# A seventh weight slot and another load order in the experts, signal spectra first in the long convolution, identity products in PE's waits

## The chip, the cores and the metric

One core of one Trainium2 chip runs the whole program. The metric is the device time of one execution in microseconds (us); every number below is of that kind or comes from one profiled execution.

## What is computed

A model of two layers on 528 tokens (16 meta tokens, then 512), width 1024, all in fp32. The first layer mixes by attention, the second by a convolution; both end in a mixture of experts. Cut to what the change touches:

```python
for layer in range(2):
    h = h + mixer[layer](rmsnorm(h, norm_mix[layer]))       # layer 0: attention, layer 1: below
    h = h + hierarchical_moe(rmsnorm(h, norm_ffn[layer]))
out = rmsnorm(h, norm_final)[:, 16:]

def hyena_conformer_mixer(y):                # layer 1
    v, g0, g1, a, g = split(y @ w_in)        # v, g0, g1 through a short depthwise convolution
    z = v
    for o in range(2):                       # filters: two sine layers, decay, both directions
        z = gate[o] * (irfft(rfft(z, 2T) * rfft(filter[o])) + z * bias[o])
    c = silu(layernorm(depthwise_conv31(a * sigmoid(g))))
    return concat([z, c]) @ w_out

def hierarchical_moe(x):                     # 4 groups of 8 experts, hidden 256
    # the best group of each token, in it the 2 best experts; gates e_gate
    out += (silu(x @ w1[e]) * (x @ w3[e]) * e_gate) @ w2[e]      # over 32 experts
```

## The kernel before, in words

Every engine has its own program; the order is written by hand, semaphores tie the engines together, and each stage is a block that all engines enter and leave together. Stages: input norm, attention (0 to 310 us), its output product with the first expert norm (`out_phase`), routing and experts of layer 0 (`route_phase`, `expert_phase`), their combination with the next norm (`combine_phase`), the input product of layer 1 with its short convolutions (the block at L1757), the long convolution (the block at L1937), its output product (L2306), routing and experts of layer 1, and the last combination.

**Experts.** Each of the 32 experts of a layer takes one tile of 64 token rows; experts with more tokens get extra tiles at the end, whose number is known only at run time (layer 0 had none here, layer 1 had two). Weights come in three parts: w1 and w3 (1 MB each, `load_w13`, L427 and L428) and w2 (1 MB, `load_w2`, L431). They go through a ring of RING = 6 slots: four are filled in the stage ahead, two in routing (`ring.fill`), and then SP, whose queue is in order, does for e = 6 to 31: wait until the hidden products of expert e - 6 are done (`s_ab`), load w1 and w3, wait until its output product is done (`s_y`), load w2. PE's loop (L724 and L725 hidden products, L734 turns the hidden rows, L716 turns the next pair's token rows, L742 and L743 output products) runs one expert behind with the output. Token rows come by pairs of experts: POOL gathers 128 rows from the stored, normed rows (`gather`, L455) into one of XBUF = 3 buffers, the third of which is the first tile of `xn` (called `rows` in the profile). That buffer is free only when POOL's scatters of rows for extra tiles (L789, two for each tile of tokens) have landed, so the third gather waits for them. POOL also sends every expert's result to DRAM (L800).

**Routing.** DVE works out the choices of each token in a long chain of small operations, with PE's counts and lists in between (L504 to L520, L633). PE waits for `s_M` (choices), `s_mine` (ranks) and then, before it turns the first pair, for the first gather.

**Combination.** DVE adds each tile's two gathered rows to the residual `h` (L988), norms them (L187), PE turns them (L197), ACT and DVE copy them out.

**Long convolution** (block at L1937). PE's order before: channel sums of `cc` (L1952), filters of t = 0 (L1980), turned signal (L1994), channel sums of the squares, filters of t = 1, then the second half of the output product, `conformer_out` (L1960, eight jobs of 8 matmul records), with the last filters between its jobs, then the filter spectra (L2023 to L2041), the signal spectra (L2059, L2065) in three groups, and filters of the second order between four inverse transforms (L2080). The second order repeats spectra and inverses. DVE folds filters (L2203, L2210, L2212, with POOL's L2166), multiplies spectra (L2229 to L2234) and unfolds (L2254 to L2260). A fold waits for POOL's sum of the fold before it (`s_fs`).

## Time and profile before

| | us |
|---|---|
| median of 3 runs | 1438.93 (1437.62 to 1441.92) |
| the profiled execution | 1447.65 |
| its span, first to last instruction | 1445.5 |
| PE busy in it | 1190.9 (82%) |
| routing and experts of layer 0 | 388 to 662 |
| combination of layer 0 | 662 to 694 |
| long convolution | 851 to 1080 |
| routing and experts of layer 1 | 1121 to 1418 |

A line of the profile names the engine, the line of the kernel, what is written and read, how often, and how long. "x8" of a fp32 product are four matmuls of two records each. The weights and all stores of SP share one hardware queue; POOL's indirect transfers have another.

### The profile page before, as it was taken

To read this page: it belongs to the slowest core of one execution; us is meant where nothing else is said; L and a number is where in the kernel's file an instruction comes from. 1 tells how busy PE (TensorE), PEld (TensorE's weight loads), DVE (VectorE), ACT (ScalarE), POOL (GpSimd) and SP (SyncE) were. 2 spreads that over 40 slices of the span, in tenths; PEclk is the share of its full clock that TensorE was granted. 3 is DMA by queue.
4 is the path that set the end of the run, shared out by engine and by line. 5 is a ranking of instruction groups with operands and counts; after the bars stand their busy time and mean duration, and the time that the engine had idled before them with its cause. 6 is when DMAs were issued, how large, how long until landed. Compare 5 with 4: busy or idle time off the path is not lost. (4 is left out here: it accounts for less than half of the span.)

```text
span 1445.5 us, 16249 instructions
## 1 busy us (share of the span) xinstructions
PE 1190.9 (82%) x6394; PEld 764.2 (53%) x6394; DVE 561.7 (39%) x1062; ACT 270.5 (19%) x510; POOL 215.4 (15%) x264
## 2 busy tenths in 40 slices
PE   6999888779779998772899987978889689977770
PEld 5784566445445555441688863334355445544530
DVE  2401486542321211114468986068153412211114
ACT  3000455421111111002221132200202101110001
POOL 1110120200042121113000002022010322211102
PEclk9999899889879999996799998989999699999995
DMA  7300039536268999975322310000029789999955
GB/s 264 108 15 0 12 98 318 187 145 254 115 249 344 418 418 417 419 326 201 108 73 73 113 63 0 0 0 1 1 84 384 268 337 418 418 417 418 405 201 197
DMA packets 73593, 299.48 MB, mean 207 GB/s; under 512 B 30013, under 2 KB 30525, under 8 KB 47208
## 3 DMA queue, kind: packets, MB, share of 16 engines
q1 hardware_dynamic: 58728, 272.36, 48.8%
q0 software_dynamic: 14464, 25.49, 4.9%
q8 instruction: 55, 0.90, 0.3%
q10 hardware_dynamic: 320, 0.52, 0.2%
q14 instruction: 26, 0.21, 0.0%
HBM read 291.27 MB, written 48.96 MB: 235 GB/s over the span
## 5 line engine op out<-in xcount | busy, mean ns | idle before, releaser
L724 PE MATMUL ps<-m_w,m_xgT 128*64 128x256 f32 x1056 | 250.3, 392 | 47.4 <-DMA m_w<-in_moe_w 43.1
L725 PE MATMUL ps<-m_w,m_xgT 128*64 128x256 f32 x1056 | 251.0, 393 | 0.0
L724 PEld LDWEIGHTS ps<-m_w,m_xgT 128*64 128x64 f32 x1056 | 147.0, 142 | 144.3 <-issue 86.4
L1804 PE MATMUL ps<-yT_c,c_w 128*128 128x264 f32 x640 | 148.0, 396 | 0.6 <-PEq L957 0.6
L725 PEld LDWEIGHTS ps<-m_w,m_xgT 128*64 128x64 f32 x1056 | 147.2, 142 | 0.0
L742 PE MATMUL ps<-m_w,m_hT 128*64 128x512 f32 x264 | 129.1, 612 | 16.9 <-issue 15.5
L1804 PEld LDWEIGHTS ps<-yT_c,c_w 128*128 128x128 f32 x640 | 125.0, 196 | 23.7 <-issue 1.8
L743 PE MATMUL ps<-m_w,m_hT 128*64 128x512 f32 x264 | 130.2, 617 | 0.0
L800 POOL DMA_INDIRECT ys_rows<-rows,m_y_rows x64 | 63.6, 994 | 368.1 <-DVE rows L772 367.5
L768 DVE COPY m_hT<-ps 128x128 f32<-128x128 f32 x66 | 19.2, 291 | 249.2 <-PE ps L734 249.2
L772 DVE COPY rows<-ps 128x512 f32<-128x512 f32 x66 | 45.7, 692 | 146.6 <-PE ps L743 146.6
L755 ACT ACTIVATE m_sg<-ps 64x256 f32<-64x256 f32 x66 | 24.8, 375 | 389.0 <-PE ps L725 389.0
L1852 DVE SCALAR_TENSOR_TENSOR cc<-glu,cf_w,cc 128x528 f32<-128x528 f32 x120 | 82.6, 761 | 0.0
L1122 PE MATMUL ps<-yT_a,a_w 128*128 128x264 f32 (+2 forms) x352 | 80.4, 392 | 0.6 <-PEq L253 0.6
L1122 PEld LDWEIGHTS ps<-yT_a,a_w 128*128 128x128 f32 x352 | 67.9, 193 | 12.7 <-issue 1.1
L742 PEld LDWEIGHTS ps<-m_w,m_hT 128*64 128x64 f32 x264 | 31.3, 138 | 61.6 <-issue 58.5
L342 PE MATMUL ps<-qkT,mT 128*128 128x512 f32 x128 | 58.2, 609 | 3.8 <-DVE h L368 3.8
L176 ACT ACTIVATE rows<-h 128x1024 f32<-128x1024 f32 (+1 forms) x23 | 24.3, 1055 | 170.3 <-DVE h L2340 74.6
L197 PE MATMUL ps<-ident,rows 128*128 128x128 f32 (+1 forms) x80 | 16.6, 377 | 41.5 <-DVE rows L187 41.5
L751 ACT COPY m_xgT<-ps 128x1024 f32<-128x1024 f32 (+1 forms) x34 | 33.6, 987 | 87.1 <-PE ps L716 81.6
L2080 PE MATMUL ps<-idft,product 128*128 128x265 f32 x160 | 38.3, 398 | 3.9 <-DVE product L2234 3.9
L342 PEld LDWEIGHTS ps<-qkT,mT 128*128 128x128 f32 x128 | 24.3, 196 | 32.4 <-issue 27.6
(343 smaller groups left out, 1679.5 us busy)
## 6 DMA issues: line engine op xcount, KB each, us to landing
m_w<-in_moe_w SPq DMA_DIRECT2D x198, 1024.0 KB, 24.6
ys_rows<-in_zeros SPq DMA_DIRECT2D x24, 512.0 KB, 23.5
c_w<-in_wc SPq DMA_DIRECT2D x20, 512.0 KB, 3.5
a_w<-in_wa SPq DMA_DIRECT2D x13, 512.0 KB, 5.2
xs_rows<-in_zeros SPq DMA_DIRECT2D x8, 512.0 KB, 7.7
qkT<-in_a_w_out SPq DMA_DIRECT2D x8, 512.0 KB, 23.6
xt_rows<-rows SPq DMA_DIRECT2D x8, 512.0 KB, 3.1
h<-in_x SPq DMA_DIRECT2D x4, 512.0 KB, 5.8
```

The source lines that it names most:

```text
L342: last = pe.matmul(ps[:, j % OUT_BANKS, :], x[:, k, cols(i - 1)], w, start=k == 0, stop=k == KC - 1)
L724: pe.matmul(ps[C, bank, 0:HID], x[:, c, :], w1[r][:, c, :], start=c == 0, stop=c == KC - 1)
L725: last = pe.matmul(ps[UP, bank, 0:HID], x[:, c, :], w3[r][:, c, :], start=c == 0, stop=c == KC - 1)
L742: pe.matmul(ps[C, 5, :], hT[:, c, :], w2[r][:, c, 0:512], start=c == 0, stop=c == 1)
L743: last = pe.matmul(ps[UP, 5, :], hT[:, c, :], w2[r][:, c, 512:D], start=c == 0, stop=c == 1)
L751: act.copy(xgT[:, n % 2, :, columns], xT_banks[:, :, columns]).then_inc(s_txc, 1)
L772: dve.tensor_copy(yb[:, u, :], ps[:, 5, :]).then_inc(s_yd, 1)
L800: pool.indirect_dma_start(ys_halves, bass.IndirectOffsetOnAxis(idy[:, e:e + 1], 0), yb[:, e % 2, :], None, bounds_check=2 * SLOTS - 1, oob ...
L1122: last = pe.matmul(ps[:, 2 * s + n, 0:at.stop - at.start], wr[:, w, c, :], yT[:, c, at], start=c == 0, stop=c == KC - 1)
L1804: last = pe.matmul(ps[:, 2 * s + n, 0:HT], wr[:, j % R, c, :], yT[:, c, n * HT:(n + 1) * HT], start=c == 0, stop=c == KC - 1)
L1852: ins = dve.scalar_tensor_tensor(out=cc[:, c, :], in0=x, scalar=cw[:, c, k:k + 1], in1=cc[:, c, :], op0=ALU.mult, op1=ALU.add)
L2080: last = pe.matmul(ps[:, 4 + 2 * (c % 2) + g, 0:FL], product[:, 2 * m + g, c * P:(c + 1) * P], idft[:, 2 * m + g, :], start=m == 0, stop=m ...
```

## The change

Five parts. (1) The ring gets a seventh slot that lies in the residual `h` (tiles 0 to 3, for w1 and w3) and in the first two tiles of `xn` (w2). For that the residual is stored to DRAM behind each stored tile of normed rows and loaded back behind the last weights. Only two buffers of token rows stay, both of their own. (2) SP's order is now: w1 and w3 of expert e, then w2 of expert e - 1. The first w2 of the new slot waits until the extra rows are scattered. (3) POOL does the scatters of tiles 0 to 3 after the third gather. (4) In the long convolution the signal spectra of bins 0 and 1 come ahead of the filter spectra, and the whole conformer part moves behind the signal spectra of the second order, its jobs between the inverses. (5) `keep_busy` puts products of the identity, whose result nobody reads, in front of waits of PE: 5, 1 and 3 in each routing, 8 and then 2 for each further tile in the combination of layer 0.

```diff
-RING, EARLY = 6, 4
-PAIRS, XBUF = NE // 2, 3
+RING, EARLY = 7, 4
+PAIRS, XBUF = NE // 2, 2
...
                 sp.dma_start(xt[P * t:P * t + rows_of(t), :], xn[0:rows_of(t), t, :]).then_inc(s_xt, 16)
+                if t < NT - 1:
+                    sp.dma_start(kept[P * t:P * t + P, :], h[:, t, :]).then_inc(s_kept, 16)
...
+        def keep_busy(pe, count, bank):
+            for _ in range(count):
+                pe.matmul(ps[:, bank, :], ident[:, :], ident[:, :].unsqueeze(1).to_broadcast([P, 4, P]), start=True, stop=True)
...
+            def place_in_rows(self, xn):
+                self.w1.append(h[:, 0:2, :].rearrange("p a (c f) -> p (a c) f", f=HID))
+                self.w3.append(h[:, 2:4, :].rearrange("p a (c f) -> p (a c) f", f=HID))
+                self.w2.append(xn[:, 0:2, :])
...
             def route_tensor(pe):
+                keep_busy(pe, 5, SPARE_BANK)
                 pe.wait_ge(s_M, 1)
...
                 last.then_inc(s_nt, 1)
+                keep_busy(pe, 1, SPARE_BANK)
                 pe.wait_ge(s_mine, 1)
...
                         pool.wait_ge(s_rows, 1)
-                        pool.wait_ge(s_sc, scattered)
-                        gather(pool, XBUF - 1, xg, s_x)
                         for e in range(NE):
                             p = e // 2 + XBUF
                             if e % 2 == 0 and p < PAIRS:
                                 pool.wait_ge(s_tx, p - XBUF + 1)
                                 gather(pool, p, xg, s_x)
+                            if e == 0:
+                                for t in reversed(range(NT - 1)):
+                                    scatter_extras(pool, t, s_sc)
...
                         route_sync(sp)
+                        sp.wait_ge(s_kept, 16 * (NT - 1) * (L + 1))
+                        ring.load_w13(sp, RING - 1, RING - 1)
...
-                        for e in range(RING, NE):
-                            load_tile(e, e % RING, e - RING)
-
-                        sp.wait_ge(s_sc, scattered)
+                        for e in range(RING, NE + 1):
+                            if e < NE:
+                                sp.wait_ge(s_ab, e - RING + 1)
+                                ring.load_w13(sp, e, e % RING)
+                            if e > RING:
+                                sp.wait_ge(s_y, e - RING)
+                            else:
+                                sp.wait_ge(s_sc, scattered)
+                            ring.load_w2(sp, e - 1, (e - 1) % RING)
...
+                        sp.wait_ge(s_ab, NE // RING * RING)
+                        for t in range(NT - 1):
+                            sp.dma_start(h[:, t, :], kept[P * t:P * t + P, :]).then_inc(s_back, 16)
...
                         bases(pe)
+                        keep_busy(pe, 3, SPARE_BANK)
                         turn_pair(pe, 0)
...
                     def _(dve):
+                        dve.wait_ge(s_back, 16 * (NT - 1) * (L + 1))
...
+                                keep_busy(pe, 2 if t else 8, 2 * t % 8)
                                 turn_rows(pe, t, t, xn, 2 * t % 8)
...
                         turn_z(pe, 0)
+                        filters(pe, 0, 1)
+                        pe.wait_ge(s_tables, 16 * 6)
+                        pe.wait_ge(s_mu, 1)
+                        z_spectrum(pe, 0, (0, 1))
+                        filters(pe, 0, 2)
+                        pe.wait_ge(s_zero, 1)
+                        filter_spectrum(pe, 0)
+                        z_spectrum(pe, 0, (2, 3))
+                        pe.wait_ge(s_cx, 2)
                         pe.wait_ge(s_sq, 1)
                         channel_sums(pe, sq, s_s2)
-                        filters(pe, 0, 1)
-                        pe.wait_ge(s_wc, 16 * HYC)
                         pe.wait_ge(s_ms, 1)
-                        pe.wait_ge(s_out, HYC)
-                        for j in range(2):
-                            conformer_out(pe, j)
-                        filters(pe, 0, 2)
-                        for j in range(2, JOBS):
-                            conformer_out(pe, j)
...
+                        z_spectrum(pe, 0, (4,))
...
+                        pe.wait_ge(s_wc, 16 * HYC)
+                        pe.wait_ge(s_out, HYC)
+                        pe.wait_ge(s_cx, FC + 2)
                         for c in range(HYC):
+                            if c < HYC - 1:
+                                conformer_out(pe, 2 * c)
+                                conformer_out(pe, 2 * c + 1)
                             inverse(pe, 1, c)
+                        conformer_out(pe, JOBS - 2)
+                        conformer_out(pe, JOBS - 1)
```

SP's queue where layer 0's routing begins: `m_w_4` is slot 4, L427 and L428 load w1 and w3, L431 loads w2. Before:

```order
L427 DMA m_w_5<-in_moe_w 128x2048
L428 DMA m_w_5<-in_moe_w 128x2048
L431 DMA m_w_5<-in_moe_w 128x2048
L427 DMA m_w_0<-in_moe_w 128x2048
L428 DMA m_w_0<-in_moe_w 128x2048
L431 DMA m_w_0<-in_moe_w 128x2048
L427 DMA m_w_1<-in_moe_w 128x2048
L428 DMA m_w_1<-in_moe_w 128x2048
```

And now (L443, L444 and L447 are these three lines; `h` and `rows` are the new slot):

```order
L443 DMA m_w_5<-in_moe_w 128x2048
L444 DMA m_w_5<-in_moe_w 128x2048
L447 DMA m_w_5<-in_moe_w 128x2048
L443 DMA h<-in_moe_w 128x2048
L444 DMA h<-in_moe_w 128x2048
L443 DMA m_w_0<-in_moe_w 128x2048
L444 DMA m_w_0<-in_moe_w 128x2048
L447 DMA rows<-in_moe_w 128x2048
L443 DMA m_w_1<-in_moe_w 128x2048
L444 DMA m_w_1<-in_moe_w 128x2048
L447 DMA m_w_0<-in_moe_w 128x2048
```

Two loads (into `h`) now stand ahead of the wait for the first expert, and w2 of each expert stands behind the next expert's w1 and w3.

POOL's queue after layer 0's routing (`m_x_fresh` are the buffers of token rows, 3072x1024 the scatters). Before:

```order
L455 DMA m_x_fresh<-xt_rows,x_rows 128x1024 x2
L789 DMA xs_rows<-rows,posx 3072x1024 x10
L455 DMA rows<-xt_rows,x_rows 128x1024
L455 DMA m_x_fresh<-xt_rows,x_rows 128x1024
L800 DMA ys_rows<-rows,m_y_rows 6144x512 x2
```

And now:

```order
L472 DMA m_x_fresh<-xt_rows,x_rows 128x1024 x2
L796 DMA xs_rows<-rows,posx 3072x1024 x2
L472 DMA m_x_fresh<-xt_rows,x_rows 128x1024
L796 DMA xs_rows<-rows,posx 3072x1024 x8
L823 DMA ys_rows<-rows,m_y_rows 6144x512 x2
L472 DMA m_x_fresh<-xt_rows,x_rows 128x1024
```

The third gather has moved ahead of eight scatters; the fourth now stands behind the first two results.

PE's queue at the start of the long convolution (`w3f` filters, `product,cc` conformer, `FS,dft` filter spectra, `zt,dft` signal spectra). Before:

```order
L1994 MATMUL ps<-ident,h 128x128 x4
L1952 MATMUL ps<-CD,ones 128x264 x8
L1980 MATMUL ps<-w3f,hidf 128x512 x4
L1960 MATMUL ps<-product,cc 128x512 x8
L1980 MATMUL ps<-w3f,hidf_tail 128x512 x4
L1960 MATMUL ps<-product,cc 128x512 x24
L2023 MATMUL ps<-FS,dft 128x512 x8
```

And now:

```order
L2037 MATMUL ps<-ident,h 128x128 x4
L2023 MATMUL ps<-w3f,hidf 128x512 x4
L2100 MATMUL ps<-zt,dft 128x512 x8
L2106 MATMUL ps<-h,dft_tail 128x512 x4
L2023 MATMUL ps<-w3f,hidf_tail 128x512 x4
L2064 MATMUL ps<-FS,dft 128x512 x8
```

The 32 conformer products are gone from here (they stand between the last inverses now), and one group of signal spectra lies between the last two sets of filters.

## Rows read from the trace of the kernel before

**Rows 1.** Stretches of layer 0's experts: busy time by engine, granted clock, DMA share, GB/s

```profile
404.00:424.00 20.00, 16.25 (x99) 10.14 (x100) 4.11 (x19) 4.06 (x5) 10.83 (x12) 0.69 0.44 152
424.00:440.00 16.00, 10.16 (x56) 5.91 (x54) 1.77 (x4) 1.39 (x2) 3.07 (x3) 0.79 0.61 234
...
450.00:540.00 90.00, 85.47 (x624) 52.07 (x626) 19.67 (x42) 11.99 (x21) 21.22 (x21) 1.00 1.02 418
```

**Rows 2.** The same view, stretches around the start of layer 1's experts

```profile
1114.00:1124.00 10.00, 6.62 (x61) 6.50 (x59) 7.07 (x20) 4.00 (x7) 1.04 (x2) 0.94 0.70 252
1138.00:1157.00 19.00, 14.78 (x102) 9.43 (x104) 3.61 (x16) 4.06 (x5) 7.84 (x8) 0.77 0.44 151
1157.00:1177.00 20.00, 13.25 (x86) 7.69 (x83) 2.29 (x6) 1.76 (x3) 5.11 (x5) 0.83 0.75 286
```

**Rows 3.** Who waited for whom: us in total, times, longest

```profile
PE ps L724 <- DMA m_w<-in_moe_w: 43.1, 27, 3.3
```

**Rows 4.** PE in time, hidden products of experts 18 and 31: start, us, wait ahead

```profile
538.53 0.40 PE L724 MATMUL ps<-m_w,m_xgT 128*64 128x256 f32 x1 [1.52 <-DMA m_w<-in_moe_w]
...
645.76 0.40 PE L724 MATMUL ps<-m_w,m_xgT 128*64 128x256 f32 x1 [1.37 <-DMA m_w<-in_moe_w]
```

**Rows 5.** SP's issues in time, layer 0, expert 6

```profile
416.93 0.33 SPq L427 DMA_DIRECT2D m_w<-in_moe_w  x1
...
424.36 0.33 SPq L431 DMA_DIRECT2D m_w<-in_moe_w  x1
```

**Rows 6.** PE in time, layer 0: routing, first pair, third pair

```profile
395.03 0.90 PE L504 MATMUL ps<-m_xgT,later 128*128 128x160 f32 x2 [6.98 <-DVE m_xgT L599]
...
407.27 1.97 PE L716 MATMUL ps<-ident,m_x_fresh 128*128 128x128 f32 x8 [2.41 <-DMA m_x_fresh<-xt_rows,x_rows]
...
434.00 1.97 PE L716 MATMUL ps<-ident,rows 128*128 128x128 f32 x8 [5.84 <-DMA rows<-xt_rows,x_rows]
```

**Rows 7.** POOL in time, layer 0: first and last of ten scatters, third gather

```profile
408.43 0.88 POOL L789 DMA_INDIRECT xs_rows<-rows,posx  x1 [2.89 <-DVE posx L673]
...
419.80 0.98 POOL L789 DMA_INDIRECT xs_rows<-rows,posx  x1 [0.30 <-issue]
425.87 1.03 POOL L455 DMA_INDIRECT rows<-xt_rows,x_rows  x1 [5.09 <-DMA xs_rows<-rows,posx]
```

**Rows 8.** The gathers (L455): from issue to landing

```profile
DMA to landing us min/median/max: 3.8/9.1/10.5
```

**Rows 9.** PE in time, long convolution

```profile
854.92 3.60 PE L1980 MATMUL ps<-w3f,hidf 128*128 128x512 f32 x8
...
913.16 7.11 PE L2023 MATMUL ps<-FS,dft 128*128 128x512 f32 x16 [0.93 <-issue]
...
964.20 6.13 PE L1980 MATMUL ps<-w3f,hidf 128*128 128x512 f32 x8 [7.82 <-DVE product L2234]
...
1000.59 10.16 PE L2023 MATMUL ps<-FS,dft 128*128 128x512 f32 x16 [3.29 <-POOL FS L2166]
...
1053.99 3.85 PE L2080 MATMUL ps<-idft,product 128*128 128x265 f32 x16
1061.79 16.04 PE L2080 MATMUL ps<-idft,product 128*128 128x265 f32 x64 [3.95 <-DVE product L2234]
```

**Rows 10.** Groups of the filter folds: busy, mean ns of one, idle before

```profile
L2203 DVE TENSOR_TENSOR tm<-ps,dec 128x2048 f32<-128x2048 f32 x6 | 13.7, 2289 | 9.3 <-PE ps L1980 9.1
L2210 DVE TENSOR_TENSOR fil_uv<-tm 128x1024 f32<-128x1024 f32 x12 | 14.2, 1221 | 0.2
L2166 POOL TENSOR_TENSOR FS<-fil_uv 128x1024 f32<-128x1024 f32 x6 | 20.3, 3375 | 63.9 <-DVE fil_uv L2210 63.9
```

**Rows 11.** PE in time: combination of layer 0 and the block behind it

```profile
676.81 1.97 PE L197 MATMUL ps<-ident,rows 128*128 128x128 f32 x8 [21.59 <-DVE rows L187]
...
690.08 3.08 PE L197 MATMUL ps<-ident,rows 128*128 128x128 f32 x16 [2.64 <-DVE rows L187]
...
707.12 2.02 PE L1788 MATMUL ps<-feat,w1f 33*64 33x265 f32 x4 [3.17 <-DMA neg_time_tail<-in_neg_time]
```

More of the change, by code:

```diff
@@ L37 @@
 NX = (2 * T - 1) // CAP
+EXTRA_TURNS = [n for n in range(NE, NE + 2 * AROUND) if n % RING < RING - 1][:AROUND]
 SLOTS = (NE + NX) * CAP
@@ L441, in moe_phase @@
         def moe_phase(L, ring, scope, tiles, bank):
[L443 removed]
+            ring.place(scope, RING - 1 - EARLY)
+            ring.place_in_rows(xn)
             with ExitStack() as inner:
@@ L446, in moe_phase @@
                 xgT = al(f"m{L}_xgT", [P, 2, KC, P])
-                fresh = al(f"m{L}_x_fresh", [P, XBUF - 1, D])
-                xg = [*(fresh[:, b, :] for b in range(XBUF - 1)), xn[:, 0, :]]
+                fresh = al(f"m{L}_x_fresh", [P, XBUF, D])
+                xg = [fresh[:, b, :] for b in range(XBUF)]
                 s_x = moe_sems(*(f"x_{b}" for b in range(XBUF)))
-                tail = route_phase(L, f"m{L}_", moe_sems, al, gate, xe, tiles, bank, lambda sp: ring.fill(sp, range(EARLY, RING)),
+                tail = route_phase(L, f"m{L}_", moe_sems, al, gate, xe, tiles, bank, lambda sp: ring.fill(sp, range(EARLY, RING - 1)),
                                    xgT[:, :, :, :].rearrange("p a c n -> p (a c n)"), fresh, xg, s_x)
@@ L780, in _ @@
                         route_gpsimd(pool)
-                        for p in range(1, XBUF - 1):
+                        for p in range(1, XBUF):
                             gather(pool, p, xg, s_x)
@@ L896, in _ @@
                                 store_y(act, NE + j, j % 2, s_ye[j % 2])
-                        for u in range(2):
-                            act.wait_ge(s_yo[u], stored + 16 * PAIRS)
                         for j in range(AROUND):
@@ L902, in _ @@
                         with act.If(n_extra > AROUND):
+                            for u in range(2):
+                                act.wait_ge(s_yo[u], stored + 16 * PAIRS)
                             with act.Fori(AROUND, n_extra) as j:
@@ L909, in _ @@
                                 act.wait_ge(s_eo, 32 * (j - (AROUND - 1)))
+                        for u in range(2):
+                            act.wait_ge(s_yo[u], stored + 16 * PAIRS)
                     @block.vector
@@ L1939, in _ @@
                     def _(sp):
-                        for k in range(HYC):
-                            sp.dma_start(wo_cc[:, k, :], A["c_w_out"][(HYC + k) * P:(HYC + k + 1) * P, :]).then_inc(s_wc, 16)
                         sp.dma_start(lg[:, :, :], A["ln_gb"]).then_inc(s_lng, 16)
@@ L1944, in _ @@
                         load_column_gain(sp, A["norm_ffn1"])
+                        sp.wait_ge(s_sp, 6)
+                        for k in range(HYC):
+                            sp.dma_start(wo_cc[:, k, :], A["c_w_out"][(HYC + k) * P:(HYC + k + 1) * P, :]).then_inc(s_wc, 16)
                         sp.wait_ge(s_ab, 6)
@@ new lines, in z_spectrum @@
+                        if o or group[0]:
+                            pe.wait_ge(s_se, 2 * FC * (o + 1))
+                        if group[0] == 4:
+                            pe.wait_ge(s_cx, FC * o + (1 if o else 2))
+                        for m in group:
+                            r = spectrum_rows(m)
+                            for g in range(2):
+                                for t in range(FT - 1):
+                                    pe.matmul(ps[0:r, z_bank(o, m) + g, :], dft[:, g, t, m * P:m * P + r], zt[t][:, g, :],
+                                              start=t == 0, stop=False)
@@ L2069, in inverse @@
+                        for m in group:
+                            r = spectrum_rows(m)
+                            for g in range(2):
+                                at = tail_rows(2 * (m % 2) + g)
+                                last = pe.matmul(ps[0:r, z_bank(o, m) + g, :], dft_tail[at, m * P:m * P + r], zt[FT - 1][at, :],
+                                                 start=False, stop=True)
+                        last.then_inc(s_ab, 1)
                     def inverse(pe, o, c):
@@ L2155, in _ @@
                         copy_zt(act, 1)
+                        act.wait_ge(s_lng, 16)
+                        for c in range(HYC):
+                            act.wait_ge(s_xc, c + 1)
+                            act.activation(cc[:, c, :], cc[:, c, :], ACT.Silu, bias=lg[:, 1, c:c + 1],
+                                           scale=lg[:, 0, c:c + 1]).then_inc(s_out, 1)
                     @block.gpsimd
@@ L2219, in multiply_spectra @@
                             dve.wait_ge(s_z, HYC)
-                        for m in range(FC):
-                            bank, r, n = z_bank(m), spectrum_rows(m), FC * o + m
+                        for m in spectra:
+                            bank, r, n = z_bank(o, m), spectrum_rows(m), FC * o + m
                             dve.wait_ge(s_ab, 3 * o + m // 2 + 1)
```

147 lines of the change are left out of this document (64 added, 83 removed).

## The prediction, made before the changed kernel was run

> **What bounds the kernel now.** I read the stretches first, because PE is busy for 82% of the span and that mean hides what each stage waits for. In the middle of layer 0's experts the DMA engines are full, 418 GB/s [rows 1]. The waits then say that PE stood 27 times for weights, 43.1 us in all [rows 3], and in order of time hidden products start at the landing of their weights from expert 18 on: 13 experts in 107.2 us, 8.25 us each [rows 4]. So the second half of the experts runs at the pace of the weight stream, and each layer's end is the stream's end plus some 10 us. What can be gained there is idle time of the DMA engines at the start of the stream. Layer 0: share 0.44 in 20 us and 0.61 in 16 us, that is 11.2 + 6.2 = 17.4 us idle [rows 1]. Layer 1: 3.0 + 10.6 + 5.0 = 18.6 us [rows 2]. Three waits make it. With six slots full, SP asks for the seventh expert's weights at 416.93, after the first expert's hidden products; w2 follows at 424.36 [rows 5]. Then PE stands 5.84 us for the third pair's rows [rows 6], whose gather POOL held back until 425.87 for the scatters [rows 7], and SP stands behind PE. The long convolution is read from PE in order of time [rows 9]: it waits 7.82 us for DVE's products of the first order and 3.95 us in the second.
>
> **The change, part by part.**
>
> *Weight slot, order of loads, gather.* 1 MB takes 2.5 us at 418 GB/s, so w1 and w3 take 5.0. In layer 0's stretch from 404, 8.8 us are busy (0.44 of 20), 5.6 of them the load at 416.93; about 3.2 are the end of the fill and small transfers. Now w1 and w3 of expert 6 follow the fill (5.0), those of expert 7 come after the first hidden products (5.0), the third gather is in there too (0.5 MB, 1.25), and then SP stands until the scatters have landed. That is 14.45 us of work, so the engines run dry at 418.5 less their waits, and idle is the stream's restart minus 418.5. The restart: two scatters from 408.43; the first pair is turned at 409.3 [rows 6], the third gather goes out at about 411, and eight scatters at (419.80 - 408.43)/9 = 1.26 us each [rows 7] end at 422.5; with 2.1 us to land that is 424.6 if routing runs as before. Where the identity products keep PE at its upper level (2.4 GHz, granted 1.00), routing is shorter: its lists, counts and turns, some 7 us of PE work on the chain, ran at the lower one (granted 0.69 over the first stretch [rows 1]), and at most 3.3 us of it go. So 421.3 to 424.6, plus 1 us from issue to the first byte: idle 3.8 to 7.1, I take 5.9. Gain 17.4 - 5.9 = 11.5. PE's stall for the third pair goes too, but it is the same time, not another gain. The new order of loads puts w1 and w3 of the last expert ahead of one w2: 2.5 us earlier on the path. Layer 0: 14.0 (12.8 to 16.1).
>
> Layer 1 has the same steps, but the residual's stores cost there: 4 x 0.5 MB = 5.0 us in a stretch that had only 3.0 us idle, and that is already in the 18.6. So 18.6 - 5.9 - 5.0 + 2.5 = 10.2 (8.5 to 12). In layer 0 those stores fall where the engines idle, before 388. The residual's way back (5.0 us) is queued behind the last w2; PE has about 10 us of work left then, and DVE's first use comes later still: nothing. If that cover were gone it would cost 5 us. Sum of the experts: 24.2 (21 to 28). The seventh slot adds nothing later on: a deeper queue does not make a full stream faster.
>
> *Two buffers for token rows.* POOL now gathers pair p only after it has sent off the result of expert 2p - 5. From the turn of the pair before: turn 1.2, output products 2.0, DVE's copy 0.7, POOL's transfer 1.3: issue after 5.2 us. Pairs follow at 16.5 us in the second half, so 11.3 us are left; a gather lands in 9.1, at most 10.5 [rows 8]. It fits, by 0.8 us at the worst. In the first half, with pairs every 13 us or so, 7.8 are left and PE waits 1 to 2.5 us a pair; but there PE is ahead of the stream, and it stays no slower than it (15.5 against 16.5). Cost 0.
>
> *Convolution.* A fold is 2.29 + 2 x 1.22 on DVE and 3.38 on POOL [rows 10], 8.1 us, and the next waits for it. From the end of the first filters (854.92 + 3.60, so 858.5), three folds and 2.0 us of clearing in the first end at 884.8. PE has filters, turns and the first signal spectra (8.1) to do meanwhile, then idles about 8 us, and starts the filter spectra at 885.0 instead of 913.16. They take two groups of 8.1 (7.11 and the tails), 3.05 more because the clock will be at its lower level after that wait, as it is at 1000.59 (10.16 instead of 7.11 [rows 9]), 2.6 and 1.4 for ACT's copies, a last group of 4.7, 1.5 for its copies: 914.3. Signal spectra 8.1, channel sums 3.8, DVE's variance 0.7: 926.9. DVE's products of the last three bins (3.6, 3.6, 5.0) end at 939.2, where they ended at 964.20. That is 25.0 earlier. The second order is as before until its inverses can start, 1053.99, now 1029.0. Then PE has 32 conformer products at 0.86 (3.60 for four [rows 9]), 27.4, and four inverses, 3.85 + 16.04 less 1.7 at the lower clock, 18.2: 1074.6, and one addition of 0.7. Before, the end was 1061.79 + 16.04 and 2.5 of DVE, 1080.3. Gain 5.0. The bounds: 0, if DVE and ACT, which now share this stretch with the conformer, hold the inverses up by the 5 us; 8, if the 8 us wait leaves the clock up and the block behind starts faster.
>
> *Identity products.* One costs 0.86 at the upper clock and 1.7 at the lower. Routing: five take 4.3 to 8.5 in a wait of 6.98; one in a wait of about 1.4; three (2.6 to 5.1) in 2.41 [rows 6]. What they bring is in the restart above. In the combination eight (6.9 to 13.6) fit into the 21.59 [rows 11] less the barrier; two (1.7) fit into 2.64. The last two turns stood together (3.08); two products between them cost 1.7 and the upper clock returns 1.3. The faster start of the next block is lost: PE waits there for small loads that are issued with the block, until 707.12. Together -0.5 (+1 to -6).
>
> **Sum.** 24.2 + 5.0 - 0.5 = 28.7 us. The profiled execution, 1447.65, becomes 1419; it stands 8.7 above the median, and 1438.93 - 28.7 = 1410.2.
>
> **Rivals.**
> *Fillers in the way.* The clock falls anyway and the identity products run at 1.7 us each: five 1.6 late and three 2.7 late in each routing, which moves scatters and restart by 4.3, twice; in the combination 0.8 to 1.4 for each of three tiles and 3.4 for the last, 6.2. Together 14.8: 1425. For it: all of routing is at the lower level now. Against: five full-width products in a row are the densest work that stretch has had, and PE did get back to 1.00 in the hidden products.
> *The hole moves.* SP now stands for the scatters with every later load behind it. A scatter issued behind weights landed 5 us or more later, not 2.1 (the last at 419.80, POOL free at 425.87 [rows 7]). If POOL's chain and those landings take until 430 to 433, idle is 12 to 15 and only the order of loads and the convolution pay: about 10 us, 1429.
> *Slower: the gathers become the pace.* With two buffers a pair cannot be shorter than 5.2 us plus a landing. Landings above 11.3 us stretch each of some 13 pairs in each layer; from 12.4 us on all 28.7 us are gone (1.1 x 26). At 13 us it is 1.7 x 26 = 44 more, 1454. For it: the margin is 0.8 us, and SP will have weights queued all the time. Against: the 32 gathers behind [rows 8] already ran in the full stream and none took over 10.5. The Trainium skill ("DMA: Bandwidth & Descriptors", section "Queues, rings and completion order") says that a DMA engine takes turns between queues packet by packet. By that rule a 0.5 MB gather beside the weights would need about twice its 1.25 us and the fixed rest of the 3.8 us that a lone one took, 5 us, this rival would have no chance, and the sum would stay 28.7; the 9.1 us of the rows speak against it, so I leave it one.
>
> **How the numbers follow.** A measurement of this kernel tells apart about 0.3%, 4.3 us. Forecast 0.70, 1400 to 1420 from the bounds (37 down to 19 us); fillers 0.12; the hole moves 0.11; gathers 0.07. The range 1400 to 1426 holds the forecast and most of the fillers. The first three cases are faster than 1434.6 but for a tail of 0.02; of the last, 0.01 would end within 0.3%: faster 0.91, same 0.03, slower 0.06.
>
> **What the new profile would show.** Right: DMA share near 1 from about 425 on in layer 0, about 6 us idle ahead of it; w2 into `rows` issued between 421 and 426; no wait of several us for the third pair; filter spectra 28 us earlier, first-order products 25 us earlier, the convolution's end 5 us earlier; PE still waiting for weights in the second half. Wrong: PE waits for `m_x_fresh` in that half; PE idle time in the convolution that moved rather than went; expert stages shorter by less than 20 us together.

## The result, and the profile after

The changed kernel takes 1458.47 us (median of 4 runs, 1455.39 to 1461.52) against 1440.43 for the kernel before on the same chip (4 runs, 1437.62 to 1445.28): ratio 1.0122, 95% interval 1.0085 to 1.0158. It is 18 us slower; 28.7 us faster was forecast. The profiled execution took 1459.15 us, its span is 1457.1. In all runs below, one execution (of e3) was over 1.5% slower than the fastest of its kernel, and it stands in no ratio.

The page of the changed kernel, costliest groups:

```profile
L743 PE MATMUL ps<-m_w,m_xgT 128*64 128x256 f32 x928 | 215.9, 387 | 4.3 <-ACT m_xgT L770 4.3
...
L735 PE MATMUL ps<-ident,m_x_fresh 128*128 128x128 f32 (+1 forms) x272 | 48.9, 335 | 56.8 <-DMA m_x_fresh<-xt_rows,x_rows 56.8
```

The hidden products (L743, L724 before) no longer wait for weights, where they stood 43.1 us [rows 3]. The turns of token rows (L735) now stand 56.8 us for the gathers, in 28 waits. The same stretches as in [rows 1], and three of layer 1:

```profile
404.00:424.00 20.00, 16.56 (x95) 9.51 (x96) 3.01 (x15) 4.06 (x5) 10.42 (x11) 0.78 0.67 249
424.00:440.00 16.00, 15.57 (x117) 9.61 (x114) 3.51 (x7) 1.76 (x3) 3.36 (x5) 1.00 0.82 314
450.00:540.00 90.00, 76.31 (x510) 44.89 (x506) 16.19 (x35) 9.56 (x17) 17.21 (x17) 0.92 1.02 418
1124.00:1138.00 14.00, 12.17 (x77) 7.29 (x77) 10.65 (x45) 1.71 (x3) 1.04 (x2) 0.82 1.02 424
1150.00:1170.00 20.00, 19.57 (x140) 12.03 (x141) 2.98 (x7) 4.27 (x6) 9.84 (x10) 0.91 0.67 238
1200.00:1340.00 140.00, 119.98 (x802) 70.35 (x802) 24.61 (x52) 15.38 (x26) 26.31 (x26) 0.92 1.02 418
```

The DMA engines do start earlier: from 404 to 440 they are idle 20 x 0.33 + 16 x 0.18 = 9.5 us instead of 17.4. The weight stream then is as full as before, yet PE, busy for 85 of 90 us in the third stretch before, is busy for 76, and its granted clock fell from 1.00 to 0.92. One pair in time, PE, DVE and POOL of the changed kernel:

```profile
523.93 1.16 PE L735 MATMUL ps<-ident,m_x_fresh 128*128 128x128 f32 x8 [1.51 <-DMA m_x_fresh<-xt_rows,x_rows]
526.44 1.06 PE L761 MATMUL ps<-rows,m_hT 128*64 128x512 f32 x1
528.48 0.69 DVE L791 COPY rows<-ps 128x512 f32<-128x512 f32 x1 [5.28 <-PE ps L762]
529.96 0.99 POOL L823 DMA_INDIRECT ys_rows<-rows,m_y_rows  x1 [8.78 <-DVE rows L791]
531.26 1.04 POOL L472 DMA_INDIRECT m_x_fresh<-xt_rows,x_rows  x1 [0.30 <-issue]
...
541.14 1.04 PE L735 MATMUL ps<-ident,m_x_fresh 128*128 128x128 f32 x7 [2.46 <-DMA m_x_fresh<-xt_rows,x_rows]
```

From the turn at 523.93 the output products (at the lower clock, 1.06 a record) end at 528.4, DVE copies, POOL sends the result off at 529.96 and only then issues the next gather, 7.3 us after the turn. It lands 9.8 us later, and PE stands for it. The gathers themselves are no slower than before [rows 8]:

```profile
DMA to landing us min/median/max: 3.4/9.0/10.7
```

The turns of pairs 3 and 15, and the first hidden product of the last expert of layer 0 (pairs are counted from 0), with SP's issue of that expert's w3:

```profile
444.04 1.15 PE L735 MATMUL ps<-ident,m_x_fresh 128*128 128x128 f32 x8 [1.91 <-DMA m_x_fresh<-xt_rows,x_rows]
...
604.08 0.75 SPq L444 DMA_DIRECT2D m_w<-in_moe_w  x1
...
638.56 1.16 PE L735 MATMUL ps<-ident,m_x_fresh 128*128 128x128 f32 x8 [0.88 <-DMA m_x_fresh<-xt_rows,x_rows]
...
653.79 0.38 PE L743 MATMUL ps<-m_w,m_xgT 128*64 128x256 f32 x1
```

Pairs 3 to 15 follow at (638.56 - 444.04)/12 = 16.2 us. The last expert starts at 653.79 with no wait, although its w3, asked for at 604.08, had landed 27.9 us later, at 631.97; before, it started at its weights' landing, at 645.76 [rows 4]. Counted from the start of each span, the stream gained 13.7 us and PE lost 8.

The 11.6 us between the two profiled spans are: -1.6 up to the last product of attention's output, 9.6 from there to layer 0's last output product, 1.2 in the combination, 0.5 in the input product, -5.4 in the long convolution, 9.3 from the norm behind it to layer 1's last output product, -2.0 in the last combination.

### The profile page after: what moved, and what is told of

The parts are those of the page before. It is cut to its first block and busy times, and to the rows that moved or that the text cites. A ratio compares the mean times of both kernels' runs of the same rounds, so it can differ in the third digit from the quotient of the medians.

```text
span 1457.1 us, 16411 instructions
## 1 busy us (share of the span) xinstructions
PE 1238.0 (85%) x6462; PEld 775.4 (53%) x6462; DVE 561.3 (39%) x1062; ACT 270.4 (19%) x510; POOL 215.7 (15%) x264
## 5 line engine op out<-in xcount | busy, mean ns | idle before, releaser
L743 PE MATMUL ps<-m_w,m_xgT 128*64 128x256 f32 x928 | 215.9, 387 | 4.3 <-ACT m_xgT L770 4.3
L744 PE MATMUL ps<-m_w,m_xgT 128*64 128x256 f32 x928 | 215.9, 387 | 0.0
L743 PEld LDWEIGHTS ps<-m_w,m_xgT 128*64 128x64 f32 x928 | 130.0, 141 | 87.9 <-issue 34.4
L761 PE MATMUL ps<-m_w,m_hT 128*64 128x512 f32 x232 | 128.8, 684 | 15.2 <-issue 13.8
L744 PEld LDWEIGHTS ps<-m_w,m_xgT 128*64 128x64 f32 x928 | 130.1, 141 | 0.0
L735 PE MATMUL ps<-ident,m_x_fresh 128*128 128x128 f32 (+1 forms) x272 | 48.9, 335 | 56.8 <-DMA m_x_fresh<-xt_rows,x_rows 56.8
L735 PEld LDWEIGHTS ps<-ident,m_x_fresh 128*128 128x128 f32 (+1 forms) x272 | 39.2, 203 | 64.5 <-DMA m_x_fresh<-xt_rows,x_rows 62.0
L252 PE MATMUL ps<-ident 128*128 128x512 f32 x68 | 42.1, 770 | 9.1 <-PEq L802 8.3
```

What stands on the lines that cost most here:

```text
L252: pe.matmul(ps[:, bank, :], ident[:, :], ident[:, :].unsqueeze(1).to_broadcast([P, 4, P]), start=True, stop=True)
L735: last = pe.transpose(xT_banks[:, c, rows_in], xc[:, c, :], ident[rows_in, rows_in])
L743: pe.matmul(ps[C, bank, 0:HID], x[:, c, :], w1[r][:, c, :], start=c == 0, stop=c == KC - 1)
L744: last = pe.matmul(ps[UP, bank, 0:HID], x[:, c, :], w3[r][:, c, :], start=c == 0, stop=c == KC - 1)
L761: pe.matmul(ps[C, 5, :], hT[:, c, :], w2[r][:, c, 0:512], start=c == 0, stop=c == 1)
```

## The experiments

Twelve kernels. The table reads four things out of each profile in the same way. **A**: from PE's last product of attention's output to the last output product of layer 0's experts. **B**: from PE's last input product of layer 1 to ACT's first square of the next norm, so the long convolution with its output product. **C**: from there to the last output product of layer 1's experts. **Idle**: (1 - DMA share) of 36 us in layer 0 and of 40 us in layer 1, both starting 16 us after SP asked for w1 of expert 4 (to within 1 us); it is given where the text uses it.

A difference to the first row is to be read with care. The profile of the kernel before is of an execution 8.7 us above the median, and the one of e1 lies 3.0 below its own: A, B and C together make e1 26.6 us shorter than before, where the timed runs say 18.3.

| kernel | ratio to before, 95% interval | A | idle | C | idle | B |
|---|---|---|---|---|---|---|
| before | 1 | 272.7 | 17.3 | 321.5 | 16.0 | 242.3 |
| changed | 1.0122 (1.0085 to 1.0158) | 282.2 | 9.4 | 330.8 | 6.4 | 236.9 |
| e1, gather at the turn | 0.9873 (0.9845 to 0.9901) | 263.3 | 8.3 | 310.1 | 4.0 | 236.5 |
| e2, third buffer | 0.9866 (0.9836 to 0.9896) | 262.7 | | 313.5 | | 236.4 |
| e3, before with two buffers | 1.0297 (1.0250 to 1.0344) | 291.9 | | 330.9 | | 239.8 |
| e4, changed, no identity products | 1.0150 (1.0122 to 1.0179) | 284.3 | | 334.4 | | 236.8 |
| e5, e1 without kept stores in layer 1 | 0.9848 (0.9813 to 0.9882) | 262.5 | 9.0 | 313.0 | 8.0 | 236.9 |
| e6, before with the new convolution | 0.9938 (0.9916 to 0.9960) | 271.0 | | 319.7 | | 236.3 |
| e7, e1, load behind the first gather | 0.9833 (0.9808 to 0.9859) | 258.8 | 5.4 | 313.1 | 5.6 | 236.7 |
| e8, e1, no identity products | 0.9862 (0.9838 to 0.9886) | 264.2 | 10.4 | 316.3 | 8.4 | 236.6 |
| e9, before with the new load order | 0.9941 (0.9917 to 0.9964) | 265.7 | 12.2 | 313.3 | 10.8 | 240.0 |
| e10, before with two buffers, gather at the turn | 0.9924 (0.9899 to 0.9949) | 265.6 | 10.1 | 316.8 | 10.8 | 240.0 |
| e12, six slots, all else that pays | 0.9851 (0.9816 to 0.9886) | 260.7 | 8.6 | 312.9 | 9.2 | 236.4 |
| e13, e7, load ahead of the scatters | 0.9831 (0.9795 to 0.9866) | 259.3 | 4.0 | 313.0 | 3.6 | 236.8 |

### Where the gather stands, and how many buffers

**e1_gather_at_turn.** The changed kernel, POOL's program alone:

```diff
+pool.wait_ge(s_tx, 1)
+gather(pool, 2, xg, s_x)
+for t in reversed(range(NT - 1)):
+    scatter_extras(pool, t, s_sc)
+pool.wait_ge(s_tx, 2)
+gather(pool, 3, xg, s_x)
 for e in range(NE):
-    p = e // 2 + XBUF
-    if e % 2 == 0 and p < PAIRS:
-        pool.wait_ge(s_tx, p - XBUF + 1)
+    p = (e + 7) // 2
+    if e % 2 and p < PAIRS:
+        pool.wait_ge(s_tx, p - 1)
         gather(pool, p, xg, s_x)
-    if e == 0:
-        for t in reversed(range(NT - 1)):
-            scatter_extras(pool, t, s_sc)
```

> The changed kernel, still with two buffers for token rows, but POOL issues the gather of pair p as soon as pair p-2 is turned, ahead of its wait for the next result, instead of one pair later behind the result of expert 2p-5. Theory A (the place of the gather in POOL's order costs the time): the 28 waits of PE for m_x_fresh (56.8 us) go, pairs follow at 13 us until PE meets the weight stream, each layer's experts end some 10 us after the last weights instead of 31 us after them, so about 22 us a layer go: 1414 us (1405 to 1422). Theory B (two buffers are too few, or a gather beside the weights is slow wherever it is issued): pairs stay at 16 us, 1450 to 1460. Theory C (identity products and kept stores cost the time): 1455 to 1460.

Measured 1425.18 us, ratio 0.9873: 36 us of the kernel's 1440 come back (1.0122 - 0.9873 = 0.0249; 29 to 42 by the two intervals). POOL now waits for the turn and not for the result ahead of it, and on the page of this kernel PE stands for weights again:

```profile
L743 PE MATMUL ps<-m_w,m_xgT 128*64 128x256 f32 x928 | 217.4, 389 | 36.2 <-DMA m_w<-in_moe_w 32.4
```

```profile
526.23 1.05 POOL L472 DMA_INDIRECT m_x_fresh<-xt_rows,x_rows  x1 [3.14 <-PE ps L735]
528.89 1.00 POOL L826 DMA_INDIRECT ys_rows<-rows,m_y_rows  x1 [1.62 <-DVE rows L791]
...
539.21 1.05 POOL L472 DMA_INDIRECT m_x_fresh<-xt_rows,x_rows  x1 [3.13 <-PE ps L735]
```

The gathers are 13.0 us apart (second fence, POOL in time), PE's own pace, and of the 56.8 us that PE stood for gathers 3.3 are left. Two buffers are enough: B falls, and of Theory A the mechanism stands. Its number doesn't: 1425 lies outside 1405 to 1422, and some 10 us of the rest of the forecast were still missing, which the runs below look for.

**e2_third_buffer.** The changed kernel with XBUF = 3, the third buffer in tile 3 of `rows` (`buffer_of(p)` is 0, 1, 0, then 2, 1, 0 in turn), and POOL waiting for the scatters ahead of gather 3, at the gathers' old place.

> The changed kernel with the gathers at their old place in POOL's order, but with a third buffer again, in rows of tile 3, which are free once the scatters have landed. Theory A (what counts is how early the gather of a pair is issued): the third buffer gives back one pair of lead, as the other place does, so PE's waits for token rows go after the third pair and the time is that of the run with the gather at the turn, within 5 us: 1414 (1405 to 1422). Theory B (the number of buffers counts, not the place): also about 1414 here, but then the run with the gather at the turn stays at 1450 or more. Theory C (neither): 1455 to 1460.

1423.29 us, 0.9866, the same as e1. Either cure gives a pair its lead back. Both together were not run.

**e3_before_two.** The kernel before with `XBUF = 2`, both buffers fresh.

> The kernel before with only the third row buffer taken away, so POOL issues each gather one pair later, as in the changed kernel. Theory A: from the third pair on pairs follow at 16.2 us instead of 14.7 on average, PE never builds its lead over the weights, and each layer's experts end 12 to 16 us later: 1464 to 1472, slower than the changed kernel. Theory of the prediction (a pair that takes 15.5 to 16.5 costs nothing, since the weights take 16.5 a pair): 1440, within 4 us of the kernel before.

Ratio 1.0297, 43 us more (36 to 50), slower than either theory had it. Its page shows the same line as the changed kernel's:

```profile
L716 PE MATMUL ps<-ident,m_x_fresh 128*128 128x128 f32 (+1 forms) x272 | 47.9, 330 | 64.5 <-DMA m_x_fresh<-xt_rows,x_rows 64.5
```

This one edit, called free in the forecast, costs more than all the others were to bring.

### The identity products

**e4_no_identity** and **e8_turn_no_identity**: all four calls of `keep_busy` removed, from the changed kernel and from e1.

```diff
-keep_busy(pe, 5, SPARE_BANK)
-keep_busy(pe, 1, SPARE_BANK)
-keep_busy(pe, 3, SPARE_BANK)
-keep_busy(pe, 2 if t else 8, 2 * t % 8)
```

> The changed kernel without any of the identity products. In its trace routing to the first turned pair is 3.5 us longer than before in the first layer and 1.7 in the second, and the combination 1.2 longer. Theory A (identity products cost little, 0 to 2 us in all, and the kept stores beside the first gather cost the rest of routing's 5): 1457 to 1460. Theory C (the identity products are late and hold up routing and combination): 6 us or more less, 1444 to 1452. If they bring the clock that was forecast: 1459 to 1466.

> The kernel with the gather at the turn, without any of the identity products. In the changed kernel their removal made routing 1.5 us longer in each layer. Theory A (they bring a little clock in routing and nothing in the combination): 2 to 5 us more than the 1425.2 of the kernel with the gather at the turn, ratio to the kernel before 0.989 to 0.991. Rival (identity products in the way, as the forecast's rival had it): 0.978 to 0.985.

1.0150 and 0.9862 against 1.0122 and 0.9873 with them: neither difference can be told from none, and they have opposite signs. In the profiles e4 has A longer by 2.1 and C by 3.6, e8 by 0.9 and 6.2. The combination is 0.7 to 1.2 shorter without them (38.5 and 38.7 from the last output product to the next input product, 39.7 and 39.4 with them). From attention's last product to the first turned pair it is 28.2 us with them in both kernels, and 29.7 and 29.6 without. So they gain 1.5 us in layer 0's routing and give some of it back in the combination. That they hold anything up by 15 us is refuted. Of the expectations, e4 ended where the products bring the clock that was forecast (1465.98 us, on a chip whose kernel before was 3.9 us slower), e8 between its two ranges.

Five of them in layer 0's routing of the changed kernel, PE in time:

```profile
387.66 6.82 PE L252 MATMUL ps<-ident 128*128 128x512 f32 x10 [0.32 <-PEq L328]
```

They took 6.82 us, where the wait ahead of the same product was 6.98 before [rows 6].

### The convolution and the order of loads, alone

**e6_before_convolution.** The kernel before with the part of the diff from L1732 on and nothing else.

> The kernel before with only the new order of work in the long convolution. By the forecast's working 5.0 us less (0 to 8): 0.9965 of the kernel before (0.994 to 1.000). The stretch between the attention projections and the next layer's norm was 5.4 and 5.8 us shorter in the changed kernel and in the run with the gather at the turn, so 0.996. Rival (the gain of that stretch comes from elsewhere, or DVE and ACT give it back in the shared inverses): 1.000 within 0.002.

0.9938, just below the expected 0.994 to 1.000. B is 236.3 to 236.9 in all ten kernels with the new order, and 239.8 to 240.0 in three of the four with the old one; the fourth is the profile of before, 242.3. By the stage the order is worth 3.4 us, not the 5.4 that the first two profiles alone suggest. The timed runs say 5.8 to 12.2 us for this kernel; A and C, whose code is that of before, were 1.7 and 1.8 shorter in its profile too. What brings the rest stays open.

**e9_load_order.** The kernel before, SP's loop alone:

```diff
-for e in range(RING, NE):
-    load_tile(e, e % RING, e - RING)
+for e in range(RING, NE + 1):
+    if e < NE:
+        sp.wait_ge(s_ab, e - RING + 1)
+        ring.load_w13(sp, e, e % RING)
+    if e > RING:
+        sp.wait_ge(s_y, e - RING)
+        ring.load_w2(sp, e - 1, (e - 1) % RING)
```

> The kernel before with only the order of loads changed: w1 and w3 of expert e go ahead of w2 of expert e-1. Forecast: 2.5 us less in each layer, 5 in all, ratio 0.9965 (0.995 to 0.998); w2 of the last expert lands about 5 us after its w3 instead of 2.5, and the last output product still ends 9.5 us after w3. Rival (the later w2 holds PE up instead): 1.000 within 0.002.

0.9941, 8.5 us (5.2 to 12.0), more than the 5 in all that was expected. The profile has 7.0 in A and 8.2 in C; with the distance of the two profiled executions from their medians (8.7 above, 5.8 below) that is too much, and the timed runs leave 4 us a layer. SP's queue in time shows where they come from. The kernel before, and then this one:

```profile
440.00 0.43 SPq L427 DMA_DIRECT2D m_w<-in_moe_w  x1
```

```profile
419.15 0.33 SPq L427 DMA_DIRECT2D m_w<-in_moe_w  x1
...
423.84 0.33 SPq L427 DMA_DIRECT2D m_w<-in_moe_w  x1
...
426.58 0.33 SPq L431 DMA_DIRECT2D m_w<-in_moe_w  x1
430.03 0.33 SPq L427 DMA_DIRECT2D m_w<-in_moe_w  x1
...
441.92 0.33 SPq L431 DMA_DIRECT2D m_w<-in_moe_w  x1
```

w1 of expert 7 goes out ahead of w2 of expert 6, and w1 of expert 8 at 430.03, ahead of the output product that waits for the third pair. Before, SP stood behind that product until 440.00 with w1 of expert 8. Idle falls from 17.3 to 12.2 and from 16.0 to 10.8. The order doesn't only move the last load forward, it takes SP out from behind PE's stall. That idle time was counted once already, as the seventh slot's.

**e10_before_gather_at_turn.** e3 with POOL's program of e1, six slots and the old order of loads.

> The kernel before with six slots and its old order of loads, but two buffers for token rows and every gather issued as soon as its buffer is free, the third ahead of the scatters. It takes away PE's stall for the third pair and nothing else. By the forecast's working the second stretch of DMA idle time (6.2 and 5.0 us) hangs on that stall and the first (11.2 and 10.6) on the missing slot: 10 us less than before, 0.991 to 0.995. Rival (the seventh slot is not needed, the stall was all): 0.985 to 0.988, as with the seventh slot. Rival (the stall was hidden by the lead that PE builds afterwards): 1.000 within 0.002.

0.9924, 11 us; 10 were expected. Idle 17.3 falls to 10.1 and 16.0 to 10.8. PE's stall for the third pair goes, and with it SP's wait behind PE, so this is a second cure for the same hole. Against e3, from which it differs by the gathers' place alone, it is 0.0373 less.

### What the seventh slot adds

**e12_six_slots.** e10 with the load order of e9 and the convolution of e6: no seventh slot, no kept residual, no identity products.

> What is left of the change without the seventh slot: six slots, no residual kept, no identity products, but two row buffers with the gather at the turn, the new order of loads and the new convolution. From e10 (0.9924) and e6 (0.9938) with 2.5 us of order in each layer: 0.982 to 0.985 if the parts add. Theory S (the seventh slot is worth its 9 us of idle time in layer 0 and 9 less the 5 of the kept stores in layer 1, as the DMA shares of e10 and e1 say, so 5 to 8 us in all): this one is 3 to 8 us slower than the run with the gather at the turn, 0.989 to 0.993. Rival (the slot gives back through the first gather and the kept stores what it gains): equal to it, 0.985 to 0.988, or faster.

0.9851, against 0.9873 for e1, which has the seventh slot, too. Theory S falls. Idle in layer 0 is 8.6 against 8.3 and A is shorter without the slot; in layer 1 idle is 9.2 without it and 4.0 in e1, but 8.0 in e5 and 8.4 in e8, and C, 2.8 shorter in e1, is no shorter in the average of e1, e2, e5 and e8 (313.2 against 312.9). The closest pair is e8 and e12, which differ by the slot and the kept residual alone: 0.9862 with the slot, 0.9851 without, A 264.2 and 260.7, C 316.3 and 312.9. The ratios can't be told apart; the slot gains nothing that either shows.

**e5_no_kept_stores.**

```diff
-if t < NT - 1:
+if t < NT - 1 and len(order) == NT:
     sp.dma_start(kept[P * t:P * t + P, :], h[:, t, :]).then_inc(s_kept, 16)
...
-sp.wait_ge(s_kept, 16 * (NT - 1) * (L + 1))
+sp.wait_ge(s_kept, 16 * (NT - 1))
```

> The kernel with the gather at the turn, where the four tiles of the residual are not stored in layer 1 (the reload there brings the rows that layer 0 stored, so the last residual is another). All else is unchanged. Theory (as forecast: 4 x 0.5 MB ahead of the fill of slots 4 and 5 in a stretch whose DMA engines are full): the fill ends 5.0 us sooner in layer 1 and the experts' last output product ends 4 to 6 us sooner after the norm's start, against 310 to 316 in the runs so far; ratio to before 0.983 to 0.985. Rival (the stores fall into idle time of the engines): fill and end unchanged, 0.987 within 0.002.

Layer 1's reload then brings layer 0's residual, so the result is another; the run prices the stores alone. The fill of slots 4 and 5 does end 4.9 us sooner (18.9 us from SP's issue to the landing of w2 of expert 5, 23.8 in e1). C does not get shorter (313.0 against 310.1): idle rises from 4.0 to 8.0, since the next load waits for the first expert's hidden products in either case. The ratio, 0.9848, lies where the theory had it, 3.6 us below e1, but the two intervals overlap, and C of e1 is the shortest of all kernels with that code (e2 and e7 have 313.5 and 313.1). What the stores cost in layer 1 stays between nothing and some us.

**e7_load_behind_gather.** e1, and ahead of the seventh slot's w1 and w3 SP waits for the first gather:

```diff
 sp.wait_ge(s_kept, 16 * (NT - 1) * (L + 1))
+sp.wait_ge(s_x[0], gathered[0] + 16)
 ring.load_w13(sp, RING - 1, RING - 1)
```

> The kernel with the gather at the turn, where SP holds the seventh slot's w1 and w3 back until the first gather of token rows has landed. That gather takes 8.3 and 8.5 us from issue to the first turn in the changed kernel, against 4.2 and 5.9 in the kernel before, where nothing was queued beside it. Theory D (the seventh slot's load beside the first gather delays routing's end by 3 to 4 us in each layer, and so the restart of the weight stream): 4 to 7 us less than 1425.2, ratio to before 0.982 to 0.985. Rival (the bytes have to come anyway, the delay moves into the stream): 0.987 within 0.0015.

In the changed kernel, POOL and PE in time:

```profile
400.95 1.19 POOL L472 DMA_INDIRECT m_x_fresh<-xt_rows,x_rows  x1 [11.65 <-DVE x_rows L646]
...
423.25 0.97 POOL L796 DMA_INDIRECT xs_rows<-rows,posx  x1 [0.30 <-issue]
```

```profile
402.69 4.43 PE L252 MATMUL ps<-ident 128*128 128x512 f32 x6
409.22 1.97 PE L735 MATMUL ps<-ident,m_x_fresh 128*128 128x128 f32 x8 [2.10 <-DMA m_x_fresh<-xt_rows,x_rows]
```

The first pair is turned 8.3 us after its gather's issue. In e10, with only the end of the fill of slots 4 and 5 beside it, that took 3.9 (406.72 to 410.64), and in e7 6.2 (405.22 to 411.42). From attention's last product to that turn it is 26.6 us instead of 28.2. In e7 and e10 alike the gather lands less than 1 us behind the last load of that fill, which ends 26.4 us after attention's last product in e7 and 24.4 in e10. The kept stores stand ahead of it in e7 alone; that they are the reason was not tested in layer 0. A falls by 4.5 us from e1, idle from 8.3 to 5.4, and the ratio from 0.9873 to 0.9833. In layer 1 nothing changes: the fill itself is still running when that gather goes out. The intervals of e1 and e7 overlap, and the runs were on two chips, so the gain rests on A: 262.5 to 264.2 in e1, e2, e5 and e8, 258.8 and 259.3 in e7 and e13.

**e13_load_ahead_of_scatters.** e7, and at e = 7 SP loads w1 and w3 of experts 7 and 8 before it waits for the scatters, then w2 of 6 and 7.

> The kernel that holds the seventh slot's load behind the first gather (0.9833), and in which SP also asks for w1 and w3 of expert 8 before it waits for the scatters; w2 of experts 6 and 7 follow. The DMA engines stood idle for about 3 us in each layer between the load of expert 7 and w2 of expert 6. Theory: those 3 us go, twice, 4 to 6 us less than the run before it: ratio 0.979 to 0.981. Rival (the loads delay the scatters' landing and the gap only moves): 0.983 within 0.002.

0.9831, as e7. Idle is 4.0 and 3.6, the least of all, 1.4 and 2.0 less than in e7 and not 3. A and C stay, 259.3 and 313.0, and layer 0's last w3 lands 249.7 us after attention's last product, against 249.2 in e7. The rival's number holds. Why the filled gap doesn't bring the stream's end forward stays open.

## Why the prediction was wrong, point by point

- **"Two buffers for token rows. Cost 0" failed**, and it decided the sign: 36 us in the changed kernel (e1), 43 alone (e3). The mechanism was the forecast's own rival, the gathers as the pace. Two steps in the forecast's working were off. First, the 5.2 us from a turn to the next gather's issue. Where the clock stayed up it was 5.9: between the end of DVE's copy (528.48 + 0.69 = 529.17) and POOL's transfer (529.96) lie 0.8 us that the sum lacks. And it was 7.3 to 7.6 behind nine of the twelve turns from pair 3 to pair 14, where the clock fell after PE's wait and the four output products took 2.7 to 3.5 us, not 2.0. Second, and worse, a pair's 15.5 us was held against the stream's 16.5 us a pair as if the two ran in step. They don't: PE has 16 pairs to do, while the stream brings 25 experts with seven slots full. In the changed kernel PE had 15.2 us of work between the last turn and the last expert (638.56 to 653.79) and waited for no other engine in it. With w3 at 631.97, the last pair had to be turned by 616.8: from 444.04 that allows 14.4 us a pair. The forecast's own figures, seven pairs at 15.5 and five at 16.5, make 191 us and, from the measured 444.04, a turn at 635.0, which is 18.2 us too late. They were not far off as a pace, 15.9 on average where 16.2 was measured; what they were compared with was wrong. What PE did before was 13.0 us a pair in the first half, which built the lead on which the second half lived.
- **The rival's price** was 5.2 plus landing from 12.4 us on. Landings were 9.0, 10.7 at most, and it happened all the same. The point from which it decides was wrong for the same reason.
- **Restart of the stream, 421.3 to 424.6.** w2 of expert 6 went out at 427.21. The last of ten scatters left POOL at 423.25 + 0.97 = 424.2 instead of 422.5, and landed 3.0 us later, behind a weight load issued at 418.3, instead of 2.1. Idle 9.4 and 6.4 us instead of 5.9. A miss by 3.5 us in layer 0, on the way of the rival in which the hole moves, but far from its 12 to 15.
- **The kept stores** were to cost 0 in layer 0 and 5.0 in layer 1. In layer 1 they moved the fill by 4.9 and the end by nothing that C shows (e5). In layer 0 the way to the first turn was 3.5 us longer (28.2 against 24.7). With the seventh slot's own load held back from the first gather (e7) it is 1.6 shorter, and A 4.5: so this load is part of it. The rest goes with a fill that ends 2.0 us later in e7 than in e10, perhaps behind the kept stores, for which no run of layer 0 was made. This cost wasn't in the sum.
- **Order of loads, 2.5 a layer:** some 4 by the timed runs, 7 to 8 by the profile (e9), as it also takes SP out from behind PE's stall. **Seventh slot, 11.5 and 7.7:** nothing that the runs can tell from zero on top of the order and the early gather (e8 and e12). Counted from attention's last product, layer 0's last w3 landed at 263.0 us before, at 251.0 in the changed kernel, at 253.7 and 254.6 with seven slots in e1 and e8, and at 251.2 with six in e12. The sum for the experts was 24.2; e1 has 9.4 in A and 11.4 in C, and e2, e5 and e8 8.5 to 10.2 and 5.2 to 8.5, so 14 to 21 against a profile of before that is some us too long, and mostly not by the means named. The gains of e6, e9 and e10 (0.0062, 0.0059, 0.0076) would add to 0.0197, and together in e12 they are 0.0149, a gap that the intervals don't quite settle. Idle in layer 0 says it more clearly: e9 takes 5.1 us of it, e10 7.2, e12 with both 8.7. e9 and e10 fill in part the same hole.
- **Convolution, 5.0 (0 to 8):** right in its mechanism; 3.4 by the stage, 5.8 or more by the runs of e6. In the changed kernel, PE in time, with every stretch 9.7 us later than before (857.6 against 847.9 at the last input product):

```profile
867.47 3.60 PE L2023 MATMUL ps<-w3f,hidf 128*128 128x512 f32 x8
...
897.79 8.63 PE L2064 MATMUL ps<-FS,dft 128*128 128x512 f32 x16 [8.61 <-POOL FS L2214]
...
952.33 5.23 PE L2023 MATMUL ps<-w3f,hidf 128*128 128x512 f32 x8 [7.55 <-DVE product L2282]
...
987.83 7.13 PE L2064 MATMUL ps<-FS,dft 128*128 128x512 f32 x16 [1.60 <-POOL FS L2214]
...
1046.87 4.64 PE L2123 MATMUL ps<-idft,product 128*128 128x265 f32 x20
...
1078.52 7.03 PE L2003 MATMUL ps<-FS,cc 128*128 128x512 f32 x16
```

  Against [rows 9], less those 9.7: the filter spectra start 25.1 us earlier (28 forecast), after an idle time of 8.6 (about 8), the end of the first order's products 21.6 (25.0), the second order's spectra 22.5. The conformer's 32 products then take 28.2 (27.4).
- **Identity products, -0.5:** holds within what can be measured.
- **Signs.** "Wrong: PE waits for `m_x_fresh` in that half" came true in 28 places (both halves together), and "expert stages shorter by less than 20 us together" too: they got 18.9 longer (A and C). w2 into `rows` went out at 427.21, after the stated 421 to 426, and no wait for weights was left in the second half. The third pair was turned at 429.07 with no wait, as forecast.

## What to carry to other kernels

A queue between two engines is judged by the time by which each side must have done its nth piece, not by the two rates: an engine that starts ahead and ends level needs the faster rate in between. When a buffer is taken away, look at where the refill stands in its engine's program; here moving one gather ahead of one wait was worth as much as the buffer. And when several edits each fill the same hole (a slot, an order, an earlier gather), price the hole once: here six slots did as well as seven, and the two kernels with the lowest ratios (e7 and e13, 0.9833 and 0.9831) can't be told from e12 (0.9851).

## What the runs showed that was not expected

- Waits of 2 us in every 16 went with a granted TensorE clock of 0.92 instead of 1.00 over 90 us, with PE still busy for 85%. An output product's record takes 1.06 us where the clock fell (the lower level, 1.2 GHz) and 0.59 otherwise (2.4 GHz), so a wait for a gather also lengthened the way to the next gather's issue. Not each wait did it: behind waits of 1.91, 1.24 and 1.94 us (turns at 444.04, 458.33 and 557.82) the records stayed at 0.59 to 0.64, behind the nine others of 1.5 to 2.6 us some rose to 0.9 or more.
- A gather of 0.5 MB took 3.4 us at the least and 9.0 as the median, in the changed kernel as in e3 and e2. With the weight queue full, from pair 4 of layer 0 on, the gathers of e1 took 8.0 to 9.4 us. The Trainium skill ("DMA: Bandwidth & Descriptors", section "Queues, rings and completion order") has each engine take turns between queues packet by packet, by which the prediction works out 5 us for a gather beside the weights; the 8.0 to 9.4 us do not bear that out.
- PE's program up to the last product of attention's output is the same in all fourteen kernels, and that product ended at 381.0 to 388.0. A difference of some us between two profiled spans can be this alone: B of the kernel before stood 2.4 us above its three siblings.
